# Hybrid encoder layer on eight cores: the normalised input of blocks 3 to 7 made from a host-transposed copy of x

## The chip, the cores and the metric

One Trainium2 chip, eight cores. Each core runs the same program on one of the eight sequences of the batch, and the cores exchange nothing. The metric is the device time in microseconds of the slowest core, the median over the runs. Each core has a matrix engine (TensorE, PE), VectorE (DVE), ScalarE (ACT), GpSimd (POOL) and SyncE (SP), which here only issues DMAs.

## The reference

For one sequence x of 4096 rows by 1024 channels and a conditioning vector c:

```
shift, scale, gate = split(silu(c) @ w_ada + b_ada)
h = rms_norm(x, norm_g) * (1 + scale) + shift
a, a_glu, a_gate, u, v, b_gate = split(h @ w_in)          # 1024 columns each
y_a = silu(layer_norm(conv31(a * sigmoid(a_glu)) + conv_b)) * silu(a_gate)
y_b = u * (w_s @ layer_norm(v) + b_s, by chunks of 128 rows, 8 heads) * silu(b_gate)
out = rms_norm(x + gate * (concat(y_a, y_b) @ w_out), final_g)
```

rms_norm divides a row by the root of its mean square plus 1e-6. The change concerns only how h is made; what is computed stays the same.

## The kernel before, in words

The 4096 rows are 32 tiles of 128, or 16 half blocks of 256, or 8 blocks of 512. The matrix engine contracts over partitions, so h is needed with channels as partitions: the tile `hT` holds two blocks, each as 8 groups of 128 channels by 512 rows in bf16.

The program has three stages. Stage 1 makes h, multiplies it with the two weight column groups of the convolution's GLU, and stores both h and the GLU's result G in DRAM. Stage 2 loads h again and does the v, u and gate projections of group B with its spatial mixing, with the convolution between them. Stage 3 does the last gate, the output projection and the final norm.

Stage 1 is a loop over 64 GLU units, of which number n is 16 matmuls of 128x512 (`glu_unit`, L674) into two PSUM banks: half the columns of one tile t. From t = 8 on the units go tile by tile, so that n = 2t + u, and block i is used by the units 8i to 8i+7. Every engine walks the same loop over n in an order written out by hand:

- ACT: `tanh(n)` (L842) of one bank, then, if the dictionaries say so, `hT_evac` (L834) and `x_sq` (L824), the Square of a tile [128, 1024] with its sum.
- DVE: `glu(n)` (L1012), which joins the two banks to G; then its share of `hT_evac` (L1002), the mean of the squares `x_ms` (L985), and `x_scale` (L992), which multiplies the tile of x with the reciprocal roots of its rows and writes bf16.
- GpSimd: `x_rstd` (L571), the reciprocal roots as a power of -0.5; and `cast` (L567), DMAs that bring the weights of stage 2 from f32 to bf16.
- PE: after unit n it does `transposes` (L660) of half block h, if n is in `xt_at`: 16 transposes of 128x128, through two PSUM banks. For h from 4 on, the Squares stand at unit 4h-5 and the transposes at 4h-3; the half block is first used by unit 4h.
- SP: issues all other DMAs in one queue, in order: loads of x (`load_x`, L343) into four buffers, the store of each finished block of hT, the store of each unit's G (L367), and loads of constants and of w_ada for the gate (L361). A wait ahead of one DMA holds all behind it.

The PSUM banks are given out in a ring of eight. A unit of the GLU takes two, so that PE can be up to three units ahead of ACT and DVE. In a ScalarE evacuation the norm's gain and the shift (`Gs`, `shiftv`) are the scale and the bias of each partition.

Other lines that the argument names: L917, ACT's Identity of 512 elements with scale and bias of each partition (stage 2); L1164 and L1020, tensor_tensor on DVE with 512 contiguous elements and with 336 rearranged ones; L852, an ACT copy of 336 elements that reads with a stride.

Of the kernel before, what the change touches and what calls it, by code (L numbers as in the profile page):

```python
# [14 lines left out]
TB = 512  # L15
# [30 lines left out]
def build_program(D, S):  # L46
# [17 lines left out]
    NGP = 6  # L64

    nc = bass.Bass("TRN2", target_bir_lowering=False)
    x_d = nc.dram_tensor("x", [S, D], F32, kind="ExternalInput")
    c_d = nc.dram_tensor("c", [128, KD], F32, kind="ExternalInput")
# [15 lines left out]
    R_d = nc.dram_tensor("taps_scratch", [128, RCOLS], BF16)  # L84

# [14 lines left out]
    xt_after.update({h: 4 * h - 3 for h in range(4, NHALF)})  # L100
    x_after = {1: 0, 2: 1, 3: 3}
    x_after.update({h: 4 * h - 5 for h in range(4, NHALF)})
    xt_at = {n: h for h, n in xt_after.items()}
    x_at = {n: h for h, n in x_after.items()}
    wcast_at = {2: (24, 26), 4: (26, 28), 5: (28, 30), 6: (30, 32)}
# [63 lines left out]
    with contextlib.ExitStack() as st:  # L169
# [64 lines left out]

        T = put("T", [128, NTS, TU, 128], BF16, OV)
# [15 lines left out]
        assert OV + 74752 <= nc.sbuf_usable_end  # L251
# [4 lines left out]
        def psb(b):  # L256
# [7 lines left out]
        ld_x = [sem(f"ld_x{k}") for k in range(4)]  # L264
        ld_wu, ld_wv, ld_wb, ld_wg = (sem("ld_" + n) for n in ("wu", "wv", "wb", "wg"))
# [22 lines left out]
        s_xsq, s_xms, s_xrs, s_xs, s_hTd, s_hTa, s_th, s_G = (  # L288
            sem(n) for n in ("x_sq", "x_ms", "x_rstd", "x_scaled", "hT_dve", "hT_act", "th", "glu"))
# [49 lines left out]
        def sync_prog(sp):  # L339
# [29 lines left out]

            def store_hT(i):  # L370
                sp.wait_ge(s_hTd, 8 * (i + 1))
                sp.wait_ge(s_hTa, 8 * (i + 1))
                sp.dma_start(out=hT_ap[i], in_=hT[:, i % 2, :, :]).then_inc(st_hT[i % 2], 16)
# [85 lines left out]
            for n in range(NU + 1):  # L459
                if n >= 4 and n % 4 == 0 and n // 4 + 3 < NHALF:  # L460
                    load_x(2 * (n // 4 + 3))
                    load_x(2 * (n // 4 + 3) + 1)
                if n - 1 in xt_at and xt_at[n - 1] % 2 == 1:
                    store_hT(xt_at[n - 1] // 2)
                if n >= 1:
# [99 lines left out]
        def pool_prog(po):  # L565
# [39 lines left out]
            for h in range(4, NHALF + 2):  # L605
                if h < NHALF:
                    for t in range(2 * h, 2 * h + 2):
                        x_rstd(t)
                m = h - 6
                if m == 0:  # L610
                    po.wait_ge(s_acc, 4 * KD)
                    po.wait_ge(s_gs, 2)
                if 0 <= m < 4:
                    cast(wb[:, 1, :, :], 4, ld_wv, 2 * m, 2 * m + 2)
                if 4 <= m < 8:
# [648 lines left out]
```

## Time and profile before

| | us |
|---|---|
| median of 3 runs | 1032.29 (1031.47 to 1084.11) |
| the profiled execution, its own time | 1034.41 |
| its span on the slowest core (core 4) | 1032.9 |
| spans of the eight cores | 1022.6 to 1032.9 |
| end of the last GLU unit of stage 1, from the span's start | 293 |

The span runs from the first to the last instruction of a core; the time is taken outside and is a little longer. All durations further down are of the profiled execution. The cores were granted a TensorE clock of 0.994 to 0.998 of full speed.

### The profile page before, as it was taken

What the parts mean: (1) busy time and instruction counts of PE and PEld (TensorE: products, weight loads), DVE (VectorE), ACT (ScalarE), POOL (GpSimd) and SP (SyncE); (2) the same over time, 40 slices, a digit from 0 to 9 for tenths busy, and PEclk for the clock granted to TensorE, in tenths of its full rate; (3) what the DMA queues carried; (4) which work ended last, traced back from release to release, by engine and by line L of the source; (5) the groups of instructions that cost most, each with busy time, mean ns of one, the idle gap of its engine ahead of it and who ended that gap; (6) DMA issues with size and microseconds to landing.
All of it is one profiled execution on the core that took longest, in us unless ns stands there. A gap on an engine that the chain in (4) does not pass through costs nothing.

```text
span 1032.9 us, 17738 instructions; the slowest of 8 cores (1022.6 to 1032.9 us)
## 1 busy us (share of the span) xinstructions
PE 967.5 (94%) x5820; PEld 479.7 (46%) x5928; DVE 552.8 (54%) x1048; ACT 409.6 (40%) x709; POOL 119.2 (12%) x188
## 2 busy tenths in 40 slices
PE   0489999999999999989999998999999999999997
PEld 0344444444445555445555554454444444444443
DVE  4653344455336767656666765555643736436243
ACT  1052354444325535353535452236244252432511
POOL 1010022112100000000001010001211202112011
PEclk9999999999999999999999999999999999999999
DMA  8995779998889788878878993536445444463342
GB/s 260 308 302 165 220 186 212 238 212 209 153 232 248 192 237 226 254 243 209 253 179 205 267 221 84 170 113 220 164 165 203 150 175 163 157 217 137 123 143 102
DMA packets 132560, 204.49 MB, mean 198 GB/s; under 512 B 82246, under 2 KB 90438, under 8 KB 125304
## 3 DMA queue, kind: packets, MB, share of 16 engines
q1 hardware_dynamic: 123656, 178.72, 58.1%
q0 software_dynamic: 8816, 24.64, 10.4%
q8 instruction: 50, 0.82, 0.3%
q14 instruction: 38, 0.31, 0.1%
HBM read 160.99 MB, written 50.74 MB: 205 GB/s over the span
## 4 chain that ended last, share of the span: by engine, by line
PE 84%; DMA 8%; SPq 3%; issue 2%; DVE 1%; ACT 1%; POOL 0%; DVEq 0%; POOLq 0%; ACTq 0%
PE ps L695 29%; PE ps L742 21%; PE ps L674 20%; PE ps L784 8%; DMA sb_T<-taps_scratch 4%; SPq L416 2%; DMA sb_ada<-w_ada 2%; DMA sb_ada<-w_in 2%; PE ps L687 2%; PE ps L722 1%; PE ps L704 1%; PE ps L660 1%; SPq L411 1%; SPq L351 0%; ACT sb_junk L824 0%
## 5 line engine op out<-in xcount | busy, mean ns | idle before, releaser
L674 PE MATMUL ps<-sb_wa,sb_hT 128*128 128x512 bf16 x999 | 226.1, 383 | 8.4 <-DVE sb_wa L969 4.8
L695 PE MATMUL ps<-sb_hT,sb_wb 128*128 128x512 bf16 x992 | 227.0, 381 | 1.7
L674 PEld LDWEIGHTS ps<-sb_wa,sb_hT 128*128 128x128 bf16 x1024 | 99.9, 99 | 128.9 <-issue 14.6
L695 PEld LDWEIGHTS ps<-sb_hT,sb_wb 128*128 128x128 bf16 x1024 | 97.7, 98 | 107.5 <-issue 2.2
L742 PE MATMUL ps<-sb_wout,sb_ybt 128*128 128x512 bf16 x507 | 120.4, 379 | 0.3
L742 PE MATMUL ps<-sb_wout,sb_sga 128*128 128x512 bf16 x493 | 119.0, 379 | 1.0
L784 PE MATMUL ps<-sb_wb,sb_hT 128*128 128x512 bf16 x495 | 112.2, 379 | 1.0
L695 PE MATMUL ps<-sb_hT,sb_wg 128*128 128x512 bf16 x502 | 111.1, 379 | 0.5
L1012 DVE SCALAR_TENSOR_TENSOR sb_Gt<-sb_th,ps 128x512 bf16<-128x512 bf16 x64 | 43.9, 686 | 107.0 <-ACT sb_th L842 106.9
L928 ACT ACTIVATE sb_sgb<-ps 128x512 bf16<-128x512 f32 x64 | 38.2, 596 | 144.9 <-PE ps L695 144.9
L852 ACT ACTIVATE sb_Gp<-sb_Gw 128x336 bf16<-128x336 bf16 x128 | 94.3, 775 | 2.6 <-DMA sb_Gw<-glu_scratch 2.6
L842 ACT ACTIVATE sb_th<-ps 128x512 bf16<-128x512 f32 x64 | 38.2, 597 | 141.3 <-PE ps L674 138.4
L878 ACT ACTIVATE sb_junk<-sb_xres 128x1024 bf16<-128x1024 f32 x31 | 32.8, 1057 | 148.8 <-DVE sb_xres L1193 148.8
L1164 DVE TENSOR_TENSOR sb_ub<-ps,sb_sgb 128x512 bf16<-128x512 f32 x64 | 44.2, 691 | 85.9 <-ACT sb_sgb L928 85.9
L742 PEld LDWEIGHTS ps<-sb_wout,sb_ybt 128*128 128x128 bf16 x512 | 50.1, 98 | 60.4
L695 PEld LDWEIGHTS ps<-sb_hT,sb_wg 128*128 128x128 bf16 x512 | 50.0, 98 | 59.9
L742 PEld LDWEIGHTS ps<-sb_wout,sb_sga 128*128 128x128 bf16 x512 | 49.8, 98 | 58.8
L784 PEld LDWEIGHTS ps<-sb_wb,sb_hT 128*128 128x128 bf16 x512 | 48.4, 98 | 54.5
L1070 DVE TENSOR_TENSOR sb_sga<-sb_sact,sb_sga 128x2048 bf16<-128x2048 bf16 x16 | 19.5, 1224 | 101.0 <-ACT sb_sact L888 101.0
L917 ACT ACTIVATE sb_vhat<-ps,sb_vnm,sb_vrs 128x512 bf16<-128x512 f32 x64 | 46.3, 773 | 68.8 <-DVE sb_vnm L1152 68.8
L1020 DVE TENSOR_TENSOR sb_Gw<-ps,sb_cb 98x336 bf16<-98x336 f32 x128 | 62.2, 502 | 4.9 <-PE ps L687 4.6
L858 ACT ACTIVATE sb_sga<-ps 128x512 bf16<-128x512 f32 x64 | 37.9, 602 | 59.3 <-PE ps L695 59.3
(73 smaller groups left out, 870.4 us busy)
## 6 DMA issues: line engine op xcount, KB each, us to landing
sb_T<-taps_scratch SPq DMA_DIRECT2D x32, 1024.0 KB, 10.9
sb_xt<-x SPq DMA_DIRECT2D x32, 512.0 KB, 8.6
sb_hT<-hT_scratch SPq DMA_DIRECT2D x16, 1024.0 KB, 9.5
sb_xres<-x SPq DMA_DIRECT2D x32, 512.0 KB, 3.8
out<-sb_xres POOLq DMA_DIRECT2D x31, 512.0 KB, 3.0
sb_Gw<-glu_scratch SPq DMA_DIRECT2D x8, 1344.0 KB, 13.8
conv_scratch<-sb_Gw SPq DMA_DIRECT2D x8, 1029.0 KB
sb_ada<-w_ada SPq DMA_DIRECT2D x16, 512.0 KB, 9.1
```

The source lines that it names most:

```text
L674: mm = pe.matmul(ps[:, bs[s], :], lhsT=hT[:, (t // 4) % 2, j, (t % 4) * 128:(t % 4) * 128 + 128], rhs=wa[:, s, j, 512 * u:512 * u + 512], ...
L695: mm = pe.matmul(ps[:, b, :], lhsT=w[:, j, c * 128:(c + 1) * 128], rhs=hT[:, n % 2, j, :], start=(j == 0), stop=(j == KD - 1))
L742: mm = pe.matmul(ps[:, bs[n], :], lhsT=lhsT, rhs=wout[:, j, n * 512:(n + 1) * 512], start=(j == 0), stop=(j == 2 * KD - 1))
L784: mm = pe.matmul(ps[:, bs[u], :], lhsT=hT[:, i % 2, j, q * 128:(q + 1) * 128], rhs=wb[:, 1, j, 512 * u:512 * u + 512], start=(j == 0), sto ...
L842: ac.activation(out=th[:, n % 2, :], in_=ps[:, bank(("z", n), 1), :], func=AF.Tanh, scale=0.5).then_inc(s_th, 1)
L852: ac.activation(out=Gp[:, k % NGP, :, :], in_=Gw[:, ch % 2, :, cc:cc + CG].rearrange("p w e -> p e w"), func=AF.Copy).then_inc(s_gp, 1)
L858: ac.activation(out=sga[i % 2][:, c, :], in_=ps[:, bank(("gate", i, c)), :], func=AF.Silu).then_inc(s_sga, 1)
L917: ac.activation(out=vhat[:, q, 512 * u:512 * u + 512], in_=ps[:, bank(("v", i, q), u), :], func=AF.Identity, bias=vnm[:, t % 2:t % 2 + 1], ...
L928: ac.activation(out=sgb[:, c % 2, :], in_=ps[:, bank(("b", i, c)), :], func=AF.Silu).then_inc(s_sgb, 1)
L1012: ve.scalar_tensor_tensor(out=Gt[:, n % 8, :], in0=th[:, n % 2, :], scalar=1.0, in1=ps[:, bank(("z", n), 0), :], op0=ALU.add, op1=ALU.mult ...
L1020: ve.tensor_tensor(out=Gw[0:WIN, ch % 2, :, cc:cc + CG], in0=ps[0:WIN, bank(("cv", k)), 0:NW * CG].rearrange("p (e w) -> p w e", w=NW), in ...
L1164: ve.tensor_tensor(out=ub[:, c, :], in0=ps[:, bank(("u", i, c)), :], in1=sgb[:, c % 2, :], op=ALU.mult).then_inc(s_ub, 1)
```

## The change

The host also hands over x of blocks 3 to 7 transposed, channels as rows, 2 MB a block (`xT`). For these blocks the rows' tiles are loaded only for their squares, into two buffers (`tok`). Their reciprocal roots, one column of 128 for each of four tiles, go to DRAM and come back as one row of 512 spread over all partitions (`rb`), both by GpSimd's queue. DVE multiplies each group of the transposed x [128, 512] in place with that row, reading it in the order of the tiles, and ACT applies gain and shift and writes bf16 into hT. The ten half blocks' scalings, transposes and evacuations from PSUM are gone. `hT_made` and `xT_scale` of block i stand at the units 8i-5 to 8i-2, two groups in each; the Square and the mean of its four tiles at 8i-12 to 8i-9; the loads of the tiles at 8i-14 to 8i-11, the loads of the transposed x two units after the groups that they overwrite. Half block 5's squares move from unit 15 to unit 12. The casts of GpSimd are regrouped by block. The core of the diff:

```diff
+    TB0 = 3
...
+    xT_d = nc.dram_tensor("xT", [NB - TB0, KD // 2, 128, 2, TB], F32, kind="ExternalInput")
...
+    rstd_d = nc.dram_tensor("rstd_scratch", [NB, TB], F32)
...
-    xt_after.update({h: 4 * h - 3 for h in range(4, NHALF)})
+    xt_after.update({h: 4 * h - 3 for h in range(4, 2 * TB0)})
     x_after = {1: 0, 2: 1, 3: 3}
-    x_after.update({h: 4 * h - 5 for h in range(4, NHALF)})
+    x_after.update({h: 4 * h - 5 for h in range(4, 2 * TB0)})
+    x_after[5] = 12
     xt_at = {n: h for h, n in xt_after.items()}
     x_at = {n: h for h, n in x_after.items()}
+    tok_load = {8 * i - 14 + q: 4 * i + q for i in range(TB0, NB) for q in range(4)}
+    tok_sq = {8 * i - 12 + q: 4 * i + q for i in range(TB0, NB) for q in range(4)}
+    xT_at = {8 * i - 5 + q: (i, q) for i in range(TB0, NB) for q in range(4)}
     wcast_at = {2: (24, 26), 4: (26, 28), 5: (28, 30), 6: (30, 32)}
...
+        tok = [put("tok0", [128, D], F32, OV + 70656), put("tok1", [128, D], F32, FG0)]
+        rb = put("rb", [128, TB], F32, OV + 74752)
+        xTt = put("xTt", [128, KD, TB], F32, OV + 54272)
...
+            def load_tok(t):
+                if t - 2 >= 4 * TB0:
+                    sp.wait_ge(s_xsq, t - 1)
+                sp.dma_start(out=tok[t % 2][:], in_=x_ap[t * 128:(t + 1) * 128, :]).then_inc(ld_tok[t % 2], 16)
+
+            def load_xT(i, q):
+                if i == TB0:
+                    sp.wait_ge(s_xs, 4 * TB0)
+                else:
+                    sp.wait_ge(s_hTn, 8 * (i - 1 - TB0) + 2 * q + 2)
+                sp.dma_start(out=xTt[:, 2 * q:2 * q + 2, :], in_=xT_d.ap()[i - TB0, q]).then_inc(ld_xT[q], 16)
+
             def store_hT(i):
-                sp.wait_ge(s_hTd, 8 * (i + 1))
-                sp.wait_ge(s_hTa, 8 * (i + 1))
+                if i < TB0:
+                    sp.wait_ge(s_hTd, 8 * (i + 1))
+                    sp.wait_ge(s_hTa, 8 * (i + 1))
+                else:
+                    sp.wait_ge(s_hTn, 8 * (i - TB0 + 1))
...
-                if n >= 4 and n % 4 == 0 and n // 4 + 3 < NHALF:
+                if n >= 4 and n % 4 == 0 and n // 4 + 3 < 2 * TB0:
                     load_x(2 * (n // 4 + 3))
                     load_x(2 * (n // 4 + 3) + 1)
                 if n - 1 in xt_at and xt_at[n - 1] % 2 == 1:
                     store_hT(xt_at[n - 1] // 2)
+                if n - 2 in xT_at and xT_at[n - 2][1] == 3:
+                    store_hT(xT_at[n - 2][0])
+                if n in tok_load:
+                    load_tok(tok_load[n])
+                if n == 14:
+                    for q in range(4):
+                        load_xT(TB0, q)
+                if n - 2 in xT_at and xT_at[n - 2][0] + 1 < NB:
+                    load_xT(xT_at[n - 2][0] + 1, xT_at[n - 2][1])
...
+            def rstd_rows(i):
+                po.wait_ge(s_xrs, 4 * (i + 1))
+                po.dma_start(out=bass.AP(rstd_d, i * TB, [[4, 128], [1, 4]]), in_=rsx[:]).then_inc(st_rs, 16)
+                po.wait_ge(st_rs, 16 * (i - TB0 + 1))
+                if i > TB0:
+                    po.wait_ge(s_xmul, 8 * (i - TB0))
+                po.dma_start(out=rb[:], in_=bass.AP(rstd_d, i * TB, [[0, 128], [1, TB]])).then_inc(ld_rb, 16)
+
+            for t in range(8, 4 * TB0):
+                x_rstd(t)
+            po.wait_ge(s_acc, 4 * KD)
+            po.wait_ge(s_gs, 2)
+            for i in range(TB0, NB):
+                for t in range(4 * i, 4 * i + 4):
+                    x_rstd(t)
+                rstd_rows(i)
+                for m in {3: (0,), 4: (1, 2), 5: (3, 4), 6: (5, 6), 7: (7, 8, 9)}[i]:
+                    if m < 4:
+                        cast(wb[:, 1, :, :], 4, ld_wv, 2 * m, 2 * m + 2)
+                    elif m < 8:
+                        cast(wb[:, 0, :, :], 3, ld_wu, 2 * (m - 4), 2 * (m - 4) + 2)
+                    else:
+                        for j in range(4 * (m - 8), 4 * (m - 8) + 4, 2):
+                            cast(wb[:, 2, :, :], 5, ld_wb, j, j + 2)
             for t in range(4 * NB):
...
-                pe.wait_ge(s_hTd, 4 * (t // 2 + 1))
-                pe.wait_ge(s_hTa, 4 * (t // 2 + 1))
+                if t < 4 * TB0:
+                    pe.wait_ge(s_hTd, 4 * (t // 2 + 1))
+                    pe.wait_ge(s_hTa, 4 * (t // 2 + 1))
+                else:
+                    pe.wait_ge(s_hTn, 8 * (t // 4 - TB0 + 1))
...
             def x_sq(t):
-                ac.wait_ge(ld_x[t % 4], 16 * (t // 4 + 1))
+                if t < 4 * TB0:
+                    src = xt[:, t % 4, :]
+                    ac.wait_ge(ld_x[t % 4], 16 * (t // 4 + 1))
+                else:
+                    src = tok[t % 2][:]
+                    ac.wait_ge(ld_tok[t % 2], 16 * ((t - 4 * TB0) // 2 + 1))
                 if t >= 4:
                     ac.wait_ge(s_xms, t - 3)
                 if t:
                     ac.wait_ge(s_xsq, t)
-                ac.activation(out=junk1[:], in_=xt[:, t % 4, :], func=AF.Square,
+                ac.activation(out=junk1[:], in_=src, func=AF.Square,
                               accum_out=ssx[:, t % 4:t % 4 + 1]).then_inc(s_xsq, 1)
+
+            def hT_made(i, q):
+                if q == 0:
+                    ac.wait_ge(st_hT[i % 2], 16 * (i // 2))
+                    ac.wait_ge(*filled(("z", 8 * i - 9), 1))
+                for j in (2 * q, 2 * q + 1):
+                    ac.wait_ge(s_xmul, 8 * (i - TB0) + j + 1)
+                    ac.activation(out=hT[:, i % 2, j, :], in_=xTt[:, j, :], func=AF.Identity,
+                                  bias=shiftv[:, j:j + 1], scale=Gs[:, j:j + 1]).then_inc(s_hTn, 1)
 
...
+                if n in tok_sq:
+                    x_sq(tok_sq[n])
+                if n in xT_at:
+                    hT_made(*xT_at[n])
...
             def x_ms(t):
                 ve.wait_ge(s_xsq, t + 1)
+                if t == 4 * TB0:
+                    ve.wait_ge(s_xs, 4 * TB0)
+                if t % 4 == 0 and t // 4 > TB0:
+                    ve.wait_ge(st_rs, 16 * (t // 4 - TB0))
                 ve.tensor_scalar(out=rsx[:, t % 4:t % 4 + 1], in0=ssx[:, t % 4:t % 4 + 1], scalar1=1.0 / D,
...
+            def xT_scale(i, q):
+                if q == 0:
+                    ve.wait_ge(ld_rb, 16 * (i - TB0 + 1))
+                ve.wait_ge(ld_xT[q], 16 * (i - TB0 + 1))
+                for j in (2 * q, 2 * q + 1):
+                    part = xTt[:, j, :].rearrange("p (t r) -> p t r", t=4)
+                    ve.tensor_tensor(out=part, in0=part, in1=rb[:].rearrange("p (r t) -> p t r", t=4),
+                                     op=ALU.mult).then_inc(s_xmul, 1)
...
+                if n in tok_sq:
+                    x_ms(tok_sq[n])
+                if n in xT_at:
+                    xT_scale(*xT_at[n])
...
+    x_T = np.asarray(x_b).reshape(-1, TB, KD // 2, 2, 128).transpose(0, 2, 4, 3, 1)[3:]
```

## Rows read from the trace of the kernel before

**Rows 1.** The page: busy time by engine, and the chain that ended last.

```profile
PE 967.5 (94%) x5820; PEld 479.7 (46%) x5928; DVE 552.8 (54%) x1048; ACT 409.6 (40%) x709; POOL 119.2 (12%) x188
...
PE 84%; DMA 8%; SPq 3%; issue 2%; DVE 1%; ACT 1%; POOL 0%; DVEq 0%; POOLq 0%; ACTq 0%
```

**Rows 2.** Chain of waits, 164 to 200 us: start, us, what.

```profile
178.85 2.97 PE ps L674 x13
181.82 0.89 PE ps L660 x16
182.72 4.32 PE ps L674 x20
...
187.08 9.44 PE ps L674 x43
196.53 0.89 PE ps L660 x16
```

**Rows 3.** Timeline, 188 to 200 us: start, us, engine, line, operation.

```profile
189.72 0.60 ACT L842 ACTIVATE sb_th<-ps 128x512 bf16<-128x512 f32 x1 [2.85 <-PE ps L674]
190.21 1.05 ACT L824 ACTIVATE sb_junk<-sb_xt 128x1024 bf16<-128x1024 f32 x1
190.49 0.69 DVE L1012 SCALAR_TENSOR_TENSOR sb_Gt<-sb_th,ps 128x512 bf16<-128x512 bf16 x1 [2.77 <-ACT sb_th L842]
191.16 0.19 ACT L824 ACTIVATION_READ_ACCUMULATOR sb_junk<-sb_xt 128x1 f32 x1
...
191.46 0.15 DVE L985 TENSOR_SCALAR sb_rsx<-sb_ssx 128x1 f32<-128x1 f32 x1 [0.28 <-ACT sb_junk L824]
...
193.00 1.04 POOL L571 TENSOR_TENSOR sb_rsx<-sb_rsx,sb_negh 128x1 f32<-128x1 f32 x1 [0.67 <-DVE sb_rsx L985]
193.17 0.60 ACT L842 ACTIVATE sb_th<-ps 128x512 bf16<-128x512 f32 x1 [0.58 <-PE ps L674]
...
196.62 0.60 ACT L842 ACTIVATE sb_th<-ps 128x512 bf16<-128x512 f32 x1 [2.86 <-PE ps L674]
```

**Rows 4.** Groups by line and shape: busy us, mean ns of one, idle before.

```profile
L852 ACT ACTIVATE sb_Gp<-sb_Gw 128x336 bf16<-128x336 bf16 x128 | 94.3, 775 | 2.6 <-DMA sb_Gw<-glu_scratch 2.6
L1020 DVE TENSOR_TENSOR sb_Gw<-ps,sb_cb 98x336 bf16<-98x336 f32 x128 | 62.2, 502 | 4.9 <-PE ps L687 4.6 <-issue 0.3
...
L917 ACT ACTIVATE sb_vhat<-ps,sb_vnm,sb_vrs 128x512 bf16<-128x512 f32 x64 | 46.3, 773 | 68.8 <-DVE sb_vnm L1152 68.8
...
L1164 DVE TENSOR_TENSOR sb_ub<-ps,sb_sgb 128x512 bf16<-128x512 f32 x64 | 44.2, 691 | 85.9 <-ACT sb_sgb L928 85.9
...
L834 ACT ACTIVATE sb_hT<-ps,sb_shiftv,sb_Gs 128x256 bf16<-128x256 bf16 x64 | 30.9, 563 | 31.5 <-DVE sb_Gs L1091 24.7 <-PE ps L660 6.8
...
L992 DVE TENSOR_SCALAR sb_xs<-sb_xt,sb_rsx 128x1024 bf16<-128x1024 f32 x32 | 24.1, 753 | 8.5 <-POOL sb_rsx L571 8.2
...
L567 POOL DMA_DIRECT2D sb_wb<-w_in x12 | 11.9, 990 | 0.0
```

**Rows 5.** Windows: busy time by engine, granted clock, DMA share, GB/s.

```profile
20.00:80.00 60.00, 38.58 (x195) 21.77 (x199) 36.71 (x63) 17.86 (x34) 6.27 (x7) 0.97 0.99 311
...
140.00:248.00 108.00, 107.42 (x570) 52.37 (x580) 51.56 (x101) 46.96 (x86) 18.19 (x21) 1.00 0.93 218
```

**Rows 6.** DMA queues and issues, 140 to 248 us: median us to landing.

```profile
q0 software_dynamic: 1999, 3.85, 29.4%
...
sb_xt<-x SPq DMA_DIRECT2D x14, 512.0 KB, 9.0
...
glu_scratch<-sb_Gt SPq DMA_DIRECT2D x29, 128.0 KB, 11.0
```

**Rows 7.** Tile xt, whole span: its DMAs' time to landing.

```profile
DMA to landing us min/median/max: 4.0/8.6/14.9
```

**Rows 8.** DMA issues of the whole span: small transfers.

```profile
glu_scratch<-sb_zero SPq DMA_DIRECT2D x1, 30.0 KB, 5.5
...
sb_cact<-c SPq DMA_DIRECT2D x1, 4.0 KB, 1.7
```

More of the change, by code:

```diff
@@ L250, in build_program @@
         junk3 = put("junk3", [128, D], BF16, WB0 + 40960)
-        assert OV + 74752 <= nc.sbuf_usable_end
+        assert OV + 74752 + 4 * TB <= nc.sbuf_usable_end
         V_NORM_G, V_CLN_G, V_CLN_B, V_SLN_G, V_SLN_B, V_BSHIFT, V_BSCALE = range(7)
@@ L264, in build_program @@
         ld_x = [sem(f"ld_x{k}") for k in range(4)]
+        ld_tok = [sem(f"ld_tok{k}") for k in range(2)]
+        ld_xT = [sem(f"ld_xT{q}") for q in range(4)]
+        st_rs, ld_rb = sem("st_rstd"), sem("ld_rstd")
         ld_wu, ld_wv, ld_wb, ld_wg = (sem("ld_" + n) for n in ("wu", "wv", "wb", "wg"))
@@ L286, in build_program @@
                              "bm_made", "gate_acc", "gmat", "fold", "zeros"))
-        s_xsq, s_xms, s_xrs, s_xs, s_hTd, s_hTa, s_th, s_G = (
-            sem(n) for n in ("x_sq", "x_ms", "x_rstd", "x_scaled", "hT_dve", "hT_act", "th", "glu"))
+        s_xsq, s_xms, s_xrs, s_xs, s_hTd, s_hTa, s_th, s_G, s_xmul, s_hTn = (
+            sem(n) for n in ("x_sq", "x_ms", "x_rstd", "x_scaled", "hT_dve", "hT_act", "th", "glu", "xT_scaled",
+                             "hT_made"))
         s_bn, s_vmv, s_vms, s_vrs, s_vnm, s_vhat, s_sgb, s_ub, s_tt, s_sp, s_cev, s_gp = (
@@ L604, in pool_prog @@
                 x_rstd(t)
[L605 to L615, printed above, removed]
-                    cast(wb[:, 0, :, :], 3, ld_wu, 2 * (m - 4), 2 * (m - 4) + 2)
-                if 8 <= m < 10:
-                    for j in range(4 * (m - 8), 4 * (m - 8) + 4, 2):
-                        cast(wb[:, 2, :, :], 5, ld_wb, j, j + 2)
+            def rstd_rows(i):
[21 more added lines that the diff above has]
+                            cast(wb[:, 2, :, :], 5, ld_wb, j, j + 2)
             for t in range(4 * NB):
@@ L1232, in host_layout @@
     row = lambda v: f(np.asarray(v).reshape(1, -1))
+    x_T = np.asarray(x_b).reshape(-1, TB, KD // 2, 2, 128).transpose(0, 2, 4, 3, 1)[3:]
     return {
         "x": f(x_b),
+        "xT": f(x_T),
         "c": fm(c_b),
```

## The prediction

> **What bounds the kernel now.** I read the page's busy shares and chain first. TensorE (PE) is busy 94% of the span, and the chain that ended last runs through PE for 84% [rows 1]: the reader is to see that a microsecond of PE work removed from stage 1 is gained only while nothing else is late. Next came the chain of waits inside stage 1. Between two half blocks it is matmuls (2.97 us, then 4.32 and 9.44 us) and 16 transposes of 0.89 us, end to start with no idle time [rows 2]; the transposes start at 181.82 and 196.53 us, so a half block takes 14.71 us: four units of 3.45 us and 0.89 us of transposes. A block of eight units takes 29.4 us. Here PE alone sets the time. Third, the order of instructions on ScalarE (ACT) and VectorE (DVE) in one unit [rows 3]: tanh starts at 189.72 and again at 193.17, once per unit, with the Squares of the next tiles between. ACT and DVE are far from full, but what they do is a chain from one to the other. Last, the DMA: 0.93 busy at 218 GB/s from 140 to 248 us, against 0.99 at 311 GB/s in the loading at the start [rows 5]. The cover that the queue gives is thin already.
>
> **Removed.** Blocks 3 to 7 have 10 half blocks. PE loses 10 x 0.89 us of transposes [rows 2]: -8.9 us, all of it on the path. DVE loses two scalings of 0.75 us per half block and four evacuations, ACT loses four evacuations of 0.56 us [rows 4]; those were off the path, since PE never waits for them there.
>
> **Added on ACT and DVE.** For a block i, four units (8i-5 to 8i-2) each get two multiplications [128x512] f32 on DVE, then two Identity activations [128x512] on ACT. PE needs all of them at unit 8i; before, a half block was evacuated two whole units ahead. In the last three of these units ACT also has the Square of a token tile of block i+1, ahead of the activations, and DVE has that tile's mean, which waits for the Square, ahead of the multiplications. So everything in a unit is one chain. Prices: the nearest row to a multiplication is L1164, tensor_tensor of 512, 0.69 us; one operand of the new one is read with a step of four elements. A strided operand costs nothing visible in L1020 (same operation, 336 elements, 0.50 us: 1.49 ns an element with its fixed part, against 1.35), but ACT's L852 takes 0.775 us for 336, 2.3 ns an element, so 1.18 us for 512 is the upper end [rows 4]. I take 0.69, the same engine and operation. The lower end is 0.50 us, L1020's row. The activation is L917's form (scale and bias per partition, 512 elements): 0.77 us; the ends are 0.56 (L834, half the elements) and 0.77 [rows 4].
>
> Counted from the start of a unit's tanh [rows 3]: Square starts at 0.49, its sum is read by 1.63, the mean starts at 1.74 and ends at 1.89. Multiplications end at 2.6 and 3.3, activations run 2.7 to 3.5 and 3.4 to 4.17; the next tanh starts at about 4.1 where 3.45 is wanted: 0.65 us of lag per unit. In the first of the four units (no Square) the GLU ends at 1.46 (0.77 + 0.69), multiplications at 2.15 and 2.85, activations at 3.75: lag 0.2. At the last unit the lag is 0.2 + 2 x 0.65 = 1.5, and the block is ready 1.5 + 4.17 + 0.1 (semaphore) = 5.8 us after that tanh was due. PE is done with the unit that it still has 3.45 us on, less the 0.09 us between a unit's end and its tanh (196.53 against 196.62 in the timeline [rows 2, 3]): 3.37. **PE waits 2.4 us** before each of blocks 3, 4, 5 and 6: +9.6 us. Before block 7 no token tile is left: lag 3 x 0.2, then 3.75 + 0.1 - 3.37, +1.1 us. Lower end: 0.50 and 0.56 us make a unit end near 3.6, a wait of about 1 us or less each, 4 in all; upper end: the rival on strides.
>
> **Token loads.** Tiles go into two buffers now instead of four. The load of a block's third tile (q=2) stands in SP's unit 8i-12 and waits for the Square of q=0, which ACT does only in its own unit 8i-12, some 1.95 us after that tanh (0.2 of lag, 1.63, a semaphore). SP used to be ahead by about two units; behind its wait stand the stores of G and the loads of the host's x, which have six to seven units and are not late by this. The Square of q=2 comes two units later, at 6.9 + 0.49 + 1.5 of lag = 8.9 us. So the load has 6.95 us. In 140 to 248 us an x load takes 9.0 us to land [rows 6]; over all of them 4.0 to 14.9 [rows 7]. The loads were issued in pairs then, one now, which speaks for less, and the queue is fuller, which speaks for more; I take 9.0, so it is late by 2.05 us. The Square stands ahead of the last activations of the block that PE wants next, and so PE waits 2.05 us longer before blocks 3 to 6: **+8.2 us**. Ends: 4.0 us gives nothing, 14.9 gives 8 us each.
>
> **Reciprocal roots through DRAM.** After the last mean: a root of 1.04 us [rows 3], a DMA of 8 KB, a DMA of 256 KB in rows of 2 KB, and an issue of 1 us each on GpSimd (0.99 by its casts [rows 4]). Small DMAs landed in 1.7 to 5.5 us [rows 8], and half of an x load's range bounds the second, 3 to 9 us: in all 10 to 20 us from the tanh of unit 8i-9. The multiplications want it four units and 1.5 us later, 15.3 us, plus the 2 to 4 us that PE just lost before the block ahead. Taken at nothing; hidden behind four units of matmuls; every us over 18 would be one of PE. GpSimd's casts of w_in, queued behind, are weights for the next stage with over 50 us left. For the first such block, the loads of the host's x stand at SP's unit 14, five units ahead of use: nothing. The part before block 3 and all from unit 56 on is the same, only earlier; the start of stage 2 follows the last unit as before.
>
> **The sum.** -8.9 + 9.6 + 1.1 + 8.2 = +10.0 us on the profiled execution's 1034.41 us, 1044.4; that execution is 2.1 us over the median of the runs (1032.29), so **1042.3 us**. A difference of 2%, 20.6 us, is about what a measurement of this kernel can tell from no change.
>
> **The DMA as a whole.** A block moved 218 GB/s x 29.4 us = 6.4 MB. Added are 4 x 512 KB of host-transposed x and 256 KB of roots: 2.36 MB, together 8.8 MB. At 311 GB/s [rows 5] that is 28.2 us, less than the 32 us that a block takes by the terms above (8 x 3.45 + 2.4 + 2.05), so the volume by itself does not bind. Taken as occupied time it does: 0.93 x 29.4 = 27.3 us, plus 2.36 MB at 311 GB/s = 7.6 us, 34.9 us.
> The Trainium skill, "HBM Reference", section Specifications, gives an effective 358 GB/s per core when both cores of a pair stream. With the casts' sources read at twice the bytes written (another 1.05 MB a block) the demand is 9.8 MB, 27.4 us by that figure and 31.6 us by the 311 that the trace sustained, an estimate; the first says no bound, the second one just at the bound.
>
> **Rivals.**
> 1. *The DMA queues set the pace.* For it: 0.93 busy, x loads at 9.0 us and stores of G at like times [rows 5, 6], q0's casts holding 29.4% for 3.85 MB. Against: the share of both queues can pass one where they overlap, so it is not capacity. It decides once a block's transfers take over 32 us; at 34.9 us the four blocks 3 to 6 take 4 x (34.9 - 29.4) = +22, and the fifth gives 1.8 - 1.1 back: +21.3, **1053.6 us**, slower than before. Chance 0.18.
> 2. *The multiplication is slow on its strided operand*, 1.18 us. A unit then ends at 5.15 (lag 1.6) and the first at 4.73 (lag 1.2): waits of 1.2 + 3.24 + 5.15 + 0.1 - 3.37 = 6.3 us four times and 5.1 before block 7, while the token load is covered: -8.9 + 30.4 + 0.4 = +21.9, **1054 us**. It decides from about 0.9 us a multiplication. For: L852; against: L1020. Chance 0.12.
> The Trainium skill, "SBUF — State Buffer", section Door 1, says that reads stepping over a 16-byte line each time lose bandwidth; the step here is just 16 bytes, so by it this rival would hold. The two rows above disagree with each other on it.
> 3. *The cover holds.* Loads issued singly land in 5 to 6 us and the engines overlap more than I chain them: -8.9 + 4 = -4.9, **1027 us**; with nothing late at all 1023.4, which is also the floor, 0.9%. For: two of the four units' work is ahead of need in any case, and the landing of 9.0 us was measured on pairs. Against: the chain's durations are all rows. Chance 0.20.
> The forecast has the remaining 0.50, with its own range 1034 to 1051. That the transposes are not removed cannot be: the program issues 160 fewer.
>
> **Chances.** The range takes in the floor's neighbourhood and rivals 1 and 2 with some us of both together: 1026 to 1064. Faster by over 2% is out of reach of the terms, 0.02 for what I did not see. Slower by over 2% (above 1052.9): two thirds of rivals 1 and 2 and a little of the forecast's tail, 0.22. Within: 0.76.
>
> **What would show it.** PE: 96 transposes of line 660's kind instead of 256; idle time before matmuls of the GLU, released by ACT's hT, five times, 4 to 5 us before blocks 3 to 6 and about 1 before block 7. DVE: the multiplication at 0.69 us (1.2 for rival 2). ACT: Square of q=2 idle for a DMA for about 2 us, four times (none: rival 3). DMA: share at or over 1.0 and x loads over 12 us with PE waiting also at other units: rival 1. The prediction is wrong if PE's idle time in stage 1 grows by less than 9 us or more than 30, or if the wait for the roots (DVE behind the broadcast) shows.

## The result, and the profile after

The changed kernel takes **1094.87 us** (median of 4 runs, 1093.73 to 1097.89); the kernel before, run beside it, 1031.88. The ratio is 1.0611, 95% interval 1.0579 to 1.0644: 63 us slower. The forecast was 1042.3 us, 10 us slower, with a range up to 1064. The direction was right, the size was not: the time lies outside the range. In some executions of any of these kernels the cores of one die run several per cent longer at a lower granted clock; all ratios leave those executions out.

The page: PE's busy time, the chain that ended last, and the GLU's matmuls (busy us, mean ns, idle time before them).

```profile
PE 968.7 (89%) x5662; PEld 472.6 (43%) x5768; DVE 566.1 (52%) x1028; ACT 419.5 (38%) x709; POOL 130.6 (12%) x198
...
PE 67%; DMA 17%; issue 4%; DVE 4%; ACT 3%; SPq 3%; POOL 1%; DVEq 0%; ACTq 0%; POOLq 0%
...
L725 PE MATMUL ps<-sb_wa,sb_hT 128*128 128x512 bf16 x1001 | 236.4, 396 | 67.1 <-ACT sb_hT L889 54.0
```

Against [rows 1], PE has the same busy time, 968.7 us to 967.5, in a longer span: 89% instead of 94%, and the chain runs through PE for only 67%, through DMAs for 17. The GLU's matmuls were 226.1 us busy, 383 ns each, with 8.4 us of idle time on the page of before; now 236.4, 396 and 67.1. The transposes went as the change says, from 256 to 96 and from 18.2 to 7.6 us:

```profile
L708 PE MATMUL ps<-sb_ident_b,sb_xs 128*128 128x128 bf16 x96 | 7.6, 233 | 25.5 <-DVE sb_xs L1065 25.4
```

So of the 59.3 us by which the span grew, 58.4 are accounted for: 58.7 more of idle time and 10.3 of slower matmuls, less 10.6 of saved transposes.

The waits of stage 1 (who waited for whom: us in total, times, longest):

```profile
ACT sb_hT L889 <- DVE sb_xTt L1085: 75.1, 40, 13.2
...
PE ps L725 <- ACT sb_hT L889: 54.0, 5, 16.1
POOL sb_rb L650 <- DMA rstd_scratch<-sb_rsx: 49.5, 5, 11.6
DVE sb_xTt L1085 <- DMA sb_rb<-rstd_scratch: 37.5, 5, 11.1
...
ACT sb_junk L880 <- DMA sb_tok<-x: 1.8, 1, 1.8
```

PE waited for hT five times, once before each changed block: 16.1, 7.9, 12.8, 13.4 and 3.8 us, 54 in all. Behind it stand ACT, which waited for DVE, DVE, which waited for the broadcast row of roots, and GpSimd, which waited for the store of the roots before it could issue the broadcast. The token loads, for which I had reckoned 8 us, cost one wait of 1.8 us. The chain of waits through one block (start, us, what):

```profile
204.80 0.17 DVE sb_rsx L1058
...
205.10 1.59 POOL sb_rsx L610
...
207.25 10.76 DMA rstd_scratch<-sb_rsx
...
218.63 9.62 DMA sb_rb<-rstd_scratch
...
229.41 1.10 DVE sb_xTt L1085
...
231.31 0.57 ACT sb_th L907
231.89 1.05 ACT sb_junk L880 x2
...
234.18 1.08 DVE sb_xTt L1085
...
236.06 0.58 ACT sb_th L907
...
240.74 0.58 ACT sb_th L907
...
245.42 0.58 ACT sb_th L907
...
249.59 11.63 DMA rstd_scratch<-sb_rsx
```

The reader is to see a loop. The last mean of a block ends at 205.0 us; root, store (10.8 us to landing), broadcast (9.6), then four units at 231.3, 236.1, 240.7 and 245.4, and in the last of them the last Square of the *next* block, which stands behind them in ACT's order, and the next store at 249.6: 42.3 us from store to store, where eight units of matmuls take 27.6. The five stores stand at 119.8, 162.5, 207.3, 249.6 and 293.4 us, 42 to 45 us apart each time.

The DMAs from 140 to 325 us (KB each, median us to landing) and the two new operations (busy us, mean ns, idle before):

```profile
sb_xTt<-xT SPq DMA_DIRECT2D x16, 512.0 KB, 9.6
sb_tok<-x SPq DMA_DIRECT2D x14, 512.0 KB, 6.6
...
sb_rb<-rstd_scratch POOLq DMA_DIRECT2D x4, 256.0 KB, 9.9
...
rstd_scratch<-sb_rsx POOLq DMA_DIRECT2D x4, 2.0 KB, 10.3
```

```profile
L1085 DVE TENSOR_TENSOR sb_xTt<-sb_xTt,sb_rb 128x512 f32<-128x512 f32 x40 | 41.1, 1069 | 37.5 <-DMA sb_rb<-rstd_scratch 37.5
...
L889 ACT ACTIVATE sb_hT<-sb_xTt,sb_shiftv,sb_Gs 128x512 bf16<-128x512 f32 x40 | 32.5, 813 | 75.1 <-DVE sb_xTt L1085 75.1
```

Two KB of roots take 10.3 us to land and 256 KB of broadcast 9.9, next to a token tile of 512 KB in 6.6. The multiplication takes 1.07 us, where [rows 4] have 0.69 for a tensor_tensor of 512 elements without a step; the activation 0.81. One unit in the timeline:

```profile
236.06 0.58 ACT L907 ACTIVATE sb_th<-ps 128x512 bf16<-128x512 f32 x1
236.54 1.04 ACT L880 ACTIVATE sb_junk<-sb_tok 128x1024 bf16<-128x1024 f32 x1
...
237.78 0.15 DVE L1058 TENSOR_SCALAR sb_rsx<-sb_ssx 128x1 f32<-128x1 f32 x1 [0.28 <-ACT sb_junk L880]
237.89 2.04 DVE L1085 TENSOR_TENSOR sb_xTt<-sb_xTt,sb_rb 128x512 f32<-128x512 f32 x2
...
239.04 0.81 ACT L889 ACTIVATE sb_hT<-sb_xTt,sb_shiftv,sb_Gs 128x512 bf16<-128x512 f32 x1 [1.37 <-DVE sb_xTt L1085]
...
240.02 0.81 ACT L889 ACTIVATE sb_hT<-sb_xTt,sb_shiftv,sb_Gs 128x512 bf16<-128x512 f32 x1 [0.17 <-DVE sb_xTt L1085]
```

It is the unit of the prediction's working [rows 3], with longer parts: Square, mean at 1.72, multiplications to 3.87, the second activation to 4.77, next tanh at 4.68 where 3.45 is wanted, so 1.23 us of lag per unit instead of 0.65.

TensorE's clock (windows: PE, PEld, DVE, ACT, POOL busy, then granted clock, DMA share, GB/s):

```profile
226.00:230.00 4.00, 3.95 (x19) 1.86 (x19) 1.59 (x2) 0.40 (x1) 0.00 (x0) 1.00 0.94 136
...
234.00:238.00 4.00, 0.00 (x0) 0.00 (x0) 2.15 (x5) 3.15 (x5) 0.70 (x1) 0.95 0.56 171
238.00:242.00 4.00, 0.00 (x0) 0.00 (x0) 2.44 (x3) 2.79 (x4) 1.29 (x1) 0.50 0.76 210
...
246.00:250.00 4.00, 4.00 (x11) 1.44 (x10) 2.13 (x3) 1.04 (x2) 1.99 (x2) 0.50 0.97 262
250.00:254.00 4.00, 4.00 (x17) 1.65 (x16) 0.69 (x1) 0.60 (x1) 0.19 (x1) 0.84 1.02 301
254.00:258.00 4.00, 3.95 (x19) 1.85 (x19) 0.69 (x1) 0.60 (x1) 0.00 (x0) 1.00 1.43 174
```

PE stood idle from 232.9 us, the granted clock fell from 1.00 to 0.50 (1.2 GHz) while it did, and the first 4 us of matmuls after the wait ran there. In the 8 us from 246 PE did 28 matmuls; at a clock of 1.00 it does 19 or 20 in 4 us, 39 in 8: by these counts this wait cost about 2.3 us of slow matmuls on top of its 12.8 (an estimate). The 10.3 us of slower matmuls are of the size of five such losses.

### The profile page after: what moved, and what is told of

It is laid out like the page before. It is cut to its first block, busy times and chain, and to the rows that moved or that the text cites. A ratio compares the mean times of both kernels' runs of the same rounds, so it can differ in the third digit from the quotient of the medians.

```text
span 1092.2 us, 17397 instructions; the slowest of 8 cores (1079.6 to 1092.2 us)
## 1 busy us (share of the span) xinstructions
PE 968.7 (89%) x5662; PEld 472.6 (43%) x5768; DVE 566.1 (52%) x1028; ACT 419.5 (38%) x709; POOL 130.6 (12%) x198
## 3 DMA queue, kind: packets, MB, share of 16 engines
q0 software_dynamic: 9376, 25.97, 10.7%
## 4 chain that ended last, share of the span: by engine, by line
PE 67%; DMA 17%; issue 4%; DVE 4%; ACT 3%; SPq 3%; POOL 1%; DVEq 0%; ACTq 0%; POOLq 0%
PE ps L746 27%; PE ps L793 20%; PE ps L725 8%; PE ps L835 7%; DMA sb_T<-taps_scratch 4%; DMA rstd_scratch<-sb_rsx 4%; DMA sb_rb<-rstd_scratch 4%; DMA sb_tok<-x 3%; SPq L446 2%; DVE sb_xTt L1085 2%; DMA sb_ada<-w_ada 2%; PE ps L738 2%; DMA sb_ada<-w_in 2%; ACT sb_junk L880 2%; PE ps L773 1%
## 5 line engine op out<-in xcount | busy, mean ns | idle before, releaser
L725 PE MATMUL ps<-sb_wa,sb_hT 128*128 128x512 bf16 x1001 | 236.4, 396 | 67.1 <-ACT sb_hT L889 54.0
L725 PEld LDWEIGHTS ps<-sb_wa,sb_hT 128*128 128x128 bf16 x1024 | 102.7, 101 | 199.1 <-issue 90.8
L793 PEld LDWEIGHTS ps<-sb_wout,sb_sga 128*128 128x128 bf16 x512 | 49.8, 98 | 58.7
L615 POOL TENSOR_TENSOR sb_vrs<-sb_vrs,sb_negh 128x1 f32<-128x1 f32 x32 | 17.6, 549 | 384.8 <-DVE sb_vrs L1233 384.8
```

The source lines that it names most:

```text
L725: mm = pe.matmul(ps[:, bs[s], :], lhsT=hT[:, (t // 4) % 2, j, (t % 4) * 128:(t % 4) * 128 + 128], rhs=wa[:, s, j, 512 * u:512 * u + 512], ...
L793: mm = pe.matmul(ps[:, bs[n], :], lhsT=lhsT, rhs=wout[:, j, n * 512:(n + 1) * 512], start=(j == 0), stop=(j == 2 * KD - 1))
```

## The experiments

Each ratio is to the kernel before, measured beside it on the same chip. That kernel took 1037.9 and 1038.9 us beside runs 1 to 3, and medians of 1028.3, 1029.6 and 1031.1 beside the others. So where a run of 1 to 3 is compared with another, the difference of the plain times is given too; where the two disagree, the size is known only between them.

**1. Which part of the roots' round trip costs?** No wait for the row of roots, its DMAs kept; the row is filled with ones, so these blocks are not scaled by their roots:

```diff
-                if q == 0:
-                    ve.wait_ge(ld_rb, 16 * (i - TB0 + 1))
+                ve.wait_ge(s_rb, 1)
...
-                po.dma_start(out=rb[:], in_=bass.AP(rstd_d, i * TB, [[0, 128], [1, TB]])).then_inc(ld_rb, 16)
+                po.dma_start(out=rbx[:], in_=bass.AP(rstd_d, i * TB, [[0, 128], [1, TB]])).then_inc(ld_rb, 16)
```

> The row of roots is a constant made once on chip (so these blocks' h is not normalised); both DMAs of the roots still run, the broadcast into another tile, and nothing on DVE waits for them. Theory A (the round trip of the roots sits in a loop: last Square of the next block, root, store 10.8 us, broadcast 9.8 us, then four units of 4.68 us, 44 us a block): the wait goes, PE's idle time before blocks falls from 54 us to about 23 (4.9 us four times and 3.9), time 1042 to 1056. Rival B (the DMA volume sets the pace, and the roots are only where it shows): other loads come late instead, time over 1080.

Measured: 1.0476 (1.0371 to 1.0581). The waits that matter in it:

```profile
PE ps L728 <- ACT sb_hT L892: 52.5, 5, 16.9
...
ACT sb_junk L883 <- DMA sb_tok<-x: 33.6, 8, 11.7
```

Theory A fell as I had put it: I expected 23 us of PE waiting, and there are 52.5. By its time rival B holds. The gain over the changed kernel is 1.4% with intervals that touch, or 7 us in plain times. With the roots' wait gone, ACT waits 33.6 us for token loads: the one wait had hidden the other.

The same without either DMA of the roots (`rstd_rows` does nothing; again the row is ones):

> As the kernel before it, and neither DMA of the roots is issued. Theory A: within 5 us of that kernel, since nothing waits for them there. Rival C (the broadcast's packets, one DRAM row read by 128 partitions on each core, hold the DMA engines for the other transfers): more than 5 us less than that kernel, and x and token loads land 3 us or more earlier.

Measured: 1.0275 (1.0228 to 1.0323), 2% under the one above. PE, ACT and DVE waited for neither DMA there, only GpSimd did (38.8 us for the store), and still their going halves the wait for tokens:

```profile
PE ps L721 <- ACT sb_hT L885: 36.9, 5, 11.5
...
ACT sb_junk L876 <- DMA sb_tok<-x: 17.4, 8, 6.2
```

So C holds in the time. In the landing it does not reach the 3 us that it asked for: token loads 10.8 to 9.3 us, transposed loads 11.2 to 9.9. With the DMAs GpSimd's own waits went too, and so its casts were issued earlier; no run separates this from the DMAs themselves.

**2. Earlier Squares, to break the loop.**

```diff
-    tok_load = {8 * i - 14 + q: 4 * i + q for i in range(TB0, NB) for q in range(4)}
-    tok_sq = {8 * i - 12 + q: 4 * i + q for i in range(TB0, NB) for q in range(4)}
+    tok_load = {8 * i - 14 + q - 4 * (i > TB0): 4 * i + q for i in range(TB0, NB) for q in range(4)}
+    tok_sq = {8 * i - 12 + q - 4 * (i > TB0): 4 * i + q for i in range(TB0, NB) for q in range(4)}
```

> Token loads, Squares and so the roots of blocks 4 to 7 four units earlier, nothing else; all of the computation is there. Theory A: the roots are back before they are wanted for blocks 4 to 7; left are block 3's wait (6 to 10 us) and the chain of multiplications and activations, about 4.3 us a block; time 1045 to 1062. Rival B: the same transfers in the same room, time within 10 us of the changed kernel's 1095.

Measured: 1.0613 (1.0426 to 1.0799): no gain. A miss for A again, and as B said. The loop itself was broken: DVE no longer waited for the row of roots (37.5 us in the changed kernel). But ACT now waited 56 us for tokens, and PE 53.1 for hT.

**3. The strided read.** `in1=rb[:].rearrange("p (r t) -> p t r", t=4)` becomes `"p (t r) -> p t r"`, which mixes up the rows' roots.

> The multiplication reads the row of roots in its order in memory, not with a step of four (so rows get each other's roots). Rival D (the strided read is what costs): multiplication 0.69 instead of 1.07 us, time under 1060. Theory A: the same 0.69 us, but a unit of the chain shortens only from 4.68 to about 3.95, four units of each of five blocks, 13 to 15 us, time 1078 to 1084.

Measured: the multiplication 0.686 us instead of 1.066 (medians), the time 1.0513 (1.0467 to 1.0558), 1% or 10 us under the changed kernel, but only 3 us in plain times (1091.6). D fell, and A's 13 to 15 us were too many. The step of four costs 0.38 us a multiplication; PE's waits for hT fell from 54.0 to 46.5 us, while DVE waited longer for the row of roots, 45.9 us instead of 37.5.

**4. Four token buffers**, with and without the roots' DMAs (the buffers lie elsewhere, and block 3's loads into them also wait for the gate's sum):

```diff
-        tok = [put("tok0", [128, D], F32, OV + 70656), put("tok1", [128, D], F32, FG0)]
+        tok = [put(f"tok{k}", [128, D], F32, WB0 + 32768 + 4096 * k) for k in range(4)]
...
-                if t - 2 >= 4 * TB0:
-                    sp.wait_ge(s_xsq, t - 1)
+                if t - 4 >= 4 * TB0:
+                    sp.wait_ge(s_xsq, t - 3)
```

> Four token buffers instead of two (in room that the next stage's weights take later), so no token load waits for the Square two tiles back. Theory T (SP held behind those waits, and the late token loads that follow, are what took over when the roots' wait was gone): 15 us or more less than the changed kernel, below 1080. Theory V (the transfers added, xT and the broadcasts, are more than the queues carry, whatever waits for them): 1085 to 1100, with the roots' wait as before.

> Four token buffers, the roots a constant and no DMA of them (h of these blocks not normalised). Against the kernel with two buffers and no roots (1067). Theory T: the 17 us that ACT waited for token loads go; left is the chain of two multiplications and two activations per unit, 4.9 us before four blocks, 3.9 before the fifth: 1045 to 1052. Theory V: 1060 or more.

Measured: 1.0424 (1.0373 to 1.0475) and 1.0244 (1.0194 to 1.0295). With the roots in DRAM the two buffers cost 1.9% (22 us in plain times) and T holds. Without them T had put 15 to 22 us on them and missed: it is 1.0244 against 1.0275, 3 us, or 13 in plain times. What is left in the second:

```profile
PE ps L723 <- ACT sb_hT L887: 28.3, 5, 8.0
...
ACT sb_junk L878 <- DMA sb_tok<-x: 5.9, 3, 2.7
```

**5. The transposed loads taken away, or added to the kernel before.** First, the two-buffer kernel without roots loses the loads of blocks 4 to 7:

```diff
-                if n - 2 in xT_at and xT_at[n - 2][0] + 1 < NB:
-                    load_xT(xT_at[n - 2][0] + 1, xT_at[n - 2][1])
```

> The kernel with two buffers and no roots, and the transposed x is loaded for block 3 alone; blocks 4 to 7 work on what it left (8.4 MB of loads less, same work on all engines). Theory V: token loads land in 6 us or less, and the time falls to 1042 to 1052, what the chain on ACT and DVE costs. Theory T: token loads stay late by their own wait, 1060 or more.

Measured: 1055.1 us beside 1028.3 (a single run, so no interval), 2.6% over. Neither V's 1042 to 1052 nor T's 1060 came: without these loads the kernel is hardly faster than with them (1.0275; 12 us in plain times). PE waits as long as with four buffers:

```profile
PE ps L719 <- ACT sb_hT L883: 28.3, 5, 10.4
...
ACT sb_junk L874 <- DMA sb_tok<-x: 7.1, 3, 5.1
```

Two different ways to have the transfers nearly on time leave the same 28.3 us. Not all of it is the chain of multiplications and activations: ACT still waited 5.9 and 7.1 us for tokens. On core 0 of the run with four buffers, where ACT waited 1.0 us for them, PE waited 23.1 us for hT. So the chain is about 23 us; I had put it at 23.5 in the first expectation, and at 10.7 in the prediction.

Then the kernel before with these loads added, into room that nothing reads:

> The kernel before, which also loads the transposed x of blocks 3 to 7 into room that nothing reads, at the units at which the changed kernel does. Nothing waits for it. Theory V in its strict form (the queues can't carry it): 10 us or more over the kernel before, PE waiting in stage 1. If the volume hurts only through short leads: under 5 us over it, since the kernel before loads x six units ahead.

Measured: 1033.4 us beside 1028.3 (again a single run). The landing times (before: 9.0 us for x [rows 6]):

```profile
sb_xt<-x SPq DMA_DIRECT2D x14, 512.0 KB, 19.7
sb_xTd<-xT SPq DMA_DIRECT2D x13, 512.0 KB, 20.4
```

The volume doubles the landing time and costs little, 5 us or 0.5% in this one run, where the loads have six units of lead. The same with four broadcasts instead:

> The kernel before with four broadcasts of one DRAM row of 2 KB to 128 partitions added on GpSimd's queue, at half blocks 7, 9, 11 and 13, into room that nothing reads; nothing waits for them but the next of them. Theory C (a broadcast holds the DMA engines some 4 us): the broadcast takes 7 us or more to land here too, x loads near it land later than 9 us, and the time stays within 5 us of the kernel before because its loads have 25 us of lead. If broadcasts are slow only beside the transposed loads: they land in under 6 us.

Measured: 1.0012 (0.9995 to 1.0028).

```profile
sb_xt<-x SPq DMA_DIRECT2D x14, 512.0 KB, 9.0
...
sb_rbx<-b_gate POOLq DMA_DIRECT2D x4, 256.0 KB, 8.0
```

A broadcast of 256 KB takes 8.0 us here too, beside queues that are 0.92 busy, so it does not need the transposed loads to be slow; x loads stay at 9.0. C's first half holds, the second (x loads later) not.

**6. Everything earlier.** Four buffers with the edit of 2, and then block 4's multiplications one unit and blocks 5 to 7's two units earlier as well (`xT_at` at `8 * i - 5 - min(i - TB0, 2) + q`):

> Four token buffers, and loads and Squares of blocks 4 to 7 four units earlier; all computation is there and the roots still go through DRAM. Theory L (it is the short leads: each transfer added is late because it is wanted within two to four units, while the queues land in 10 to 20 us): the roots are back in time for blocks 4 to 7; left are block 3's roots (about 10 us) and the chain per unit (4 us a block): 12 to 28 us over the kernel before. Theory V (volume and broadcasts by themselves): 35 us or more over it, as with four buffers alone (44 us over).

> As the kernel before it, and the multiplications and activations of block 4 one unit, of blocks 5 to 7 two units earlier. Theory L: the chain of these blocks is hidden as well; left is block 3 and some of block 4: 3 to 18 us over the kernel before. If the loads of the transposed x, whose lead this shortens for blocks 4 and 5, come late: no gain over the kernel with the two lines unchanged.

Measured: 1.0557 (1.0489 to 1.0625) and 1.0538 (1.0498 to 1.0579), both slower than four buffers alone. L's numbers fell; V's, 35 us or more, held. In the second:

```profile
sb_tok<-x SPq DMA_DIRECT2D x12, 512.0 KB, 24.5
...
rstd_scratch<-sb_rsx POOLq DMA_DIRECT2D x3, 2.0 KB, 4.4
```

The small store lands in 4.4 us, but token loads in 24.5. They are still wanted two units after their issue, and at 8i-18 to 8i-15 they share units of SP's order with the previous block's transposed loads (8i-19 to 8i-16, up to two units earlier in the second) and with a store of hT.

**7. Roots kept on the chip.** On top of 6: DVE multiplies the identity with the four columns of roots, one f32 matmul with ones spreads them, DVE copies the row, and reads it with step one.

```diff
+                if n in rb_at:
+                    b, = claim(("rb", rb_at[n]))
+                    pe.wait_ge(s_dg, 4 * (rb_at[n] - TB0 + 1))
+                    mm = pe.matmul(ps[:, b, :], lhsT=ones_f[:], rhs=dg[:].rearrange("p a b -> p (a b)"), start=True, stop=True)
+                    mm.then_inc(full[b], 1)
```

> As the kernel before it, but the roots never leave the chip: DVE makes diagonals of them, one f32 matmul with ones per block spreads them (about 0.9 us of PE), DVE copies the row and reads it with step one. All computation is there. Theory L: no wait for roots anywhere, multiplications of 0.69 us; PE has 8.9 - 4.5 us less work, the extra loads cost the 5 us that they cost the kernel before: within 6 us of the kernel before on either side. Theory V: 15 us or more over it.

Measured: 1.0256 (1.0240 to 1.0272): 3% better than 6, but 26 us over the kernel before, not within 6; that is V's number again.

```profile
ACT sb_junk L885 <- DMA sb_tok<-x: 33.8, 10, 6.0
...
PE ps L815 <- DVE sb_dg L1202: 19.2, 4, 5.5
```

PE hardly waits for hT any more (1.1 us); it waits for the diagonals, and these for Squares of late token tiles. How late differs from core to core: in this execution core 6, with token loads at 13.3 us to landing, has a span of 1028.8 us, and core 5, with 18.2, one of 1054.7. The time is that of the slowest.

Three more runs take this apart, by volume and by order. `s2` drops the reloads as in 5; `s3` keeps them but puts token loads at 8i-16 to 8i-13, between the transposed loads at 8i-12 to 8i-9 and those of the block before, with the Squares back at 8i-12; `s4` does both. This order changes two things at once: the loads no longer share their units, and a token load now has four units until its Square instead of two.

```diff
-    tok_load = {8 * i - 14 + q - 4 * (i > TB0): 4 * i + q for i in range(TB0, NB) for q in range(4)}
-    tok_sq = {8 * i - 12 + q - 4 * (i > TB0): 4 * i + q for i in range(TB0, NB) for q in range(4)}
-    xT_at = {8 * i - 5 - min(i - TB0, 2) + q: (i, q) for i in range(TB0, NB) for q in range(4)}
+    tok_load = {8 * i - 14 + q - 2 * (i > TB0): 4 * i + q for i in range(TB0, NB) for q in range(4)}
+    tok_sq = {8 * i - 12 + q: 4 * i + q for i in range(TB0, NB) for q in range(4)}
+    xT_at = {8 * i - 5 - (i > TB0) + q: (i, q) for i in range(TB0, NB) for q in range(4)}
```

> The kernel with the roots spread by PE, and the transposed x loaded for block 3 alone (blocks 4 to 7 work on what it left; all engines do the same work). If the rest of 26 us is the transposed loads in front of or beside the token loads: token loads land in 10 us or less, the time within 6 us of the kernel before. If it is the chain on ACT and DVE: still 15 us or more over it.

> All computation, roots spread by PE, all loads; the token loads at units 8i-16 to 8i-13, the transposed loads at 8i-12 to 8i-9, so that the two never share a unit, Squares four units after their loads at 8i-12, multiplications from 8i-6. Bunching as the cause: ACT's wait for token loads under 8 us in all, time within 8 us of the kernel before. Volume as the cause: they still land in over 15 us, time 15 us or more over it.

> The spread order without the transposed loads of blocks 4 to 7 (their h is made from what block 3 left). The floor of this form: PE has 8.9 us less transposes and 4.5 us more for the roots, nothing waits for a transfer: 0 to 6 us less than the kernel before, if ACT and DVE's chain is hidden; 5 us or more over it if not.

| roots on chip | loads as in 6, two units of lead | loads spread, four units of lead |
|---|---|---|
| all transposed loads | 1.0256 (1.0240 to 1.0272) | 1.0146 (1.0103 to 1.0190) |
| without those of blocks 4 to 7 | 1.0120 (1.0093 to 1.0146) | 0.9995 (0.9974 to 1.0016) |

Of these four, those in the upper row make the full h; `s2` and `s4` work on what block 3 left. Either cause alone was expected to bring the time within 6 or 8 us of the kernel before; each brings 11 to 14 us and leaves 12 to 15, and they add: 1.4 and 1.5% for the volume, 1.1 and 1.3% for the order. I had called the second cause bunching, and the runs do not bear that out. It brings as much where there are no transposed loads to be bunched with. The token tiles' loads in the first run of 7 and in `s3`:

```profile
DMA to landing us min/median/max: 4.7/17.3/20.9
```

```profile
DMA to landing us min/median/max: 3.5/16.3/27.6
```

They landed hardly earlier when spread, yet ACT's wait for them fell from 33.8 to 14.1 us. So it is at least in good part the longer lead; no run changes the lead or the sharing alone. ACT's waits for token loads in `s2` and in `s3`, and PE's for hT in `s4`:

```profile
ACT sb_junk L883 <- DMA sb_tok<-x: 21.5, 6, 8.8
```

```profile
ACT sb_junk L885 <- DMA sb_tok<-x: 14.1, 3, 7.4
```

```profile
PE ps L723 <- ACT sb_hT L892: 2.3, 1, 2.3
```

In `s4` only 2.3 us of waiting for hT are left, in one wait: with multiplications of 0.69 us, one unit earlier for blocks 4 to 7, the chain is hidden. The time is that of the kernel before: the saved 8.9 us less the 4.5 that I had estimated for the roots' matmuls would have been 4 us less, 0.4%, and was not seen. In its trace these matmuls are 5.1 us, and PE's idle time before the GLU's matmuls is 10.6 us instead of 8.4: that leaves 1.6 us, which the interval of 0.2% either way cannot tell.

## Why the prediction was wrong, step by step

- **Removed transposes**, -8.9 us: held, 10.6 us by the trace's busy time, 160 transposes fewer.
- **The roots through DRAM "taken at nothing"**: this is the step that failed first. I bounded the way from the tanh of unit 8i-9 to the row at 10 to 20 us and let four units of matmuls cover it. Measured in the loop above, store and broadcast together are 20.4 us to landing, from the last mean's end at 205.0 to the multiplication's start at 228.4 it is 23.4, and from that tanh at 203.1 it is 25.3. (The store is 2 KB, not the 8 KB that I wrote.) DVE waited 37.5 us for the row over the five blocks. My own rule, that every us over 18 is one of PE, gives 7.3 of this block's 12.8 us. I also missed what this does to the order: the next block's last Square stands behind the activations that wait for the roots, so a round trip too long by some us is not absorbed by the stall ahead of it but is one side of a loop of 42 us. I had reckoned the stall as slack. Taking the roots' DMAs and the wait away is worth 3.4% by the ratios (28 us in plain times) when it is done first, and 1.8% after the token buffers.
- **The multiplication at 0.69 us**: it was 1.07. Rival 2 was to decide from about 0.9, so its condition held; it priced this at 12 us over the forecast, and run 3 took off between 3 and 10. The Trainium skill's line in "SBUF — State Buffer", section Door 1, that each access that crosses to a new 16-byte line pays a penalty, spoke for a slower multiplication, and the trace agrees: 1.066 us with a step of 16 bytes, 0.686 with none. With the activation at 0.81 instead of 0.77, the term of 10.7 us for the chain is about 23 us of PE's waiting (run 5).
- **Token loads +8.2 us**: 1.8 us in the changed kernel, where they landed in 6.6 us instead of the 9.0 that I took, and where the roots came later still. The term came back as soon as the roots' wait was gone, 33.6 us of ACT's waiting in run 1. The mechanism was there, hidden behind a longer wait.
- **The DMA as a whole, "does not bind"**: the queues did not run out, and the share from 140 to 322 us is 0.94, like the 0.93 before. Rival 1's signs (a share of 1.0, loads over 12 us, PE waiting at other units too) did not show. But once the stalls grow shorter the added volume makes loads late (9.0 to 19.7 us for x in run 5; 1.4 and 1.5% of the time in run 7), and the changed kernel wants tokens and roots within two to four units. Rival 1 named a rate, 32 us a block; what acts is landing time against lead.
- **The clock** was no term at all: the GLU's matmuls took 10.3 us more, with stretches at the lower level behind the waits.

Together PE waited 54.0 us for hT where the forecast had 18.9. Both signs that I had named for being wrong came: more than 30 us of growth, and a visible wait for the roots.

The parts overlap, so their sum depends on the order in which they are taken away. In one order (each step a difference of ratios, from the changed kernel through run 4): two buffers with roots 1.9%, the roots' DMAs 1.8%, and 2.4% for the rest. That rest, 25 us, is 28.3 us of PE's waiting, most of it the chain, and 6.8 of slower matmuls, less the saved transposes. In the other order the roots' DMAs are 3.4% (28 us in plain times) and the two buffers 0.3 (13 us). How the roots' DMAs make token tiles late when no compute engine waits for them (run 1), while a broadcast leaves x loads alone in the kernel before, stays open: leads and queue contents differ in both, and no run separates them.

## What to carry to other kernels

A step taken off the busiest engine is worth its own time only if what replaces it has as much lead as what it replaces; here 0.9 us per half block was traded for a round trip through DRAM of 20 us in a loop over two engines' orders. Check a new wait for a cycle: follow what stands behind the waiting instruction until the instruction that it waits for in the next round. Added loads cost little where everything is issued six units ahead (0.5% in one run), and 1.4 to 1.5% where tokens are wanted in two to four. Doubling the lead of the token loads, with a new order, brought 1.1 to 1.3% though they landed hardly sooner. The best form here that computes everything is still 1.5% slower than the kernel before.

## What the runs showed of the hardware

- A DRAM store of 128 pieces of 16 bytes, 2 KB in all, took 10.3 us to land (median) with the DMA share at 0.94, and 4.4 in the second kernel of run 6.
- One row of 2 KB read by 128 partitions, 256 KB, took 8.0 us to land when added to the kernel before, nearly as long as 512 KB of x (9.0).
- An f32 tensor_tensor of 512 elements takes 1.07 us instead of 0.69 when one operand is read with a step of 16 bytes.
- In a wait of 12.8 us without matmuls the granted clock fell from 1.00 to 0.50, and was still there in the first 4 us of matmuls after it; the next 4 us had 0.84, then 1.00.
